# Expert teams in threes: overflow products divided over two real teams

## What was changed

Teams are taken in threes: two real ones, a and b, and one overflow team, o. The eight steps of a and b in `up` carry the four of o, one after every second step. The gather serves three teams: twelve evacuations (eight of the real columns, four of the overflow columns, with 128 columns to a matmul) in place of eight. The overflow rows have a buffer `xgo` of their own; some small tiles move or grow. Four gathers in place of six. The last team is now an overflow team.

```diff
-TEAM_ORDER = [0, 1, 2, 8, 3, 9, 4, 10, 5, 11, 6, 7]
+TEAM_ORDER = [0, 1, 8, 2, 3, 9, 4, 5, 10, 6, 7, 11]
...
+    for d in range(TRIPLES):
+        three = TEAMS[3 * d:3 * d + 3]
+        yield from ((tile, c) for team in three for c in range(4) for tile in team)
+        yield from ((tile, c) for team in three for c in (4, 5) for tile in team)
...
+    xgo = ar("xgo", [P, TEAM, DT, CAP])
...
-            for i in range(8):
-                n = g * 8 + i
-                bank = 2 + i % 2
+            for i in range(12):
+                n = g * 12 + i
...
+                per, cols = (2, slice(0, T)) if i < 8 else (4, slice(T, T + P))
...
             for c in range(4):
                 up_step(p, c)
-                if p + 1 in OVER_TEAMS:
-                    up_step(p + 1, c)
+                if c % 2:
+                    up_step(p // 3 * 3 + 2, p % 3 * 2 + c // 2)
...
-        for p in range(len(TEAMS)):
-            if p in OVER_TEAMS:
-                down(p - 1)
-                turn(p)
-                gather(p // 2 + 1)
-                combine(p - 1)
-                down(p)
-            else:
-                up(p)
-                if p % 2 and p // 2 + 1 < TILE_GROUPS:
-                    gather(p // 2 + 1)
-                if p and p - 1 not in OVER_TEAMS:
-                    down(p - 1)
-                turn(p)
-                if p:
-                    combine(p - 1)
-        down(len(TEAMS) - 1)
+        for d in range(TRIPLES):
+            a, b, o = 3 * d, 3 * d + 1, 3 * d + 2
+            up(a)
+            turn(a)
+            if d:
+                combine(a - 1)
+            up(b)
+            down(a)
+            turn(b)
+            combine(a)
+            down(b)
+            turn(o)
+            if d + 1 < TRIPLES:
+                gather(d + 1)
+            combine(b)
+            down(o)
         combine(len(TEAMS) - 1)
```

More of the change, by code:

```diff
@@ L41 @@
 GROUP = 2 * TEAM
-TILE_GROUPS = (TILES + GROUP - 1) // GROUP
+TRIPLES = N_EXP // GROUP
 PICK_AT = 27
-TEAM_ORDER = [0, 1, 2, 8, 3, 9, 4, 10, 5, 11, 6, 7]
+TEAM_ORDER = [0, 1, 8, 2, 3, 9, 4, 5, 10, 6, 7, 11]
 TEAMS = [tuple(t for t in range(TEAM * q, TEAM * q + TEAM) if t < TILES) for q in TEAM_ORDER]
-assert len(TEAMS) == 2 * TILE_GROUPS
-OVER_TEAMS = [p for p, team in enumerate(TEAMS) if team[0] >= N_EXP]
-assert all(p % 2 and p - 1 not in OVER_TEAMS for p in OVER_TEAMS)
+assert len(TEAMS) == 3 * TRIPLES
 RING = 8
@@ L67, in expert_stream @@
 def expert_stream():
-    for p, team in enumerate(TEAMS):
-        yield from ((tile, c) for c in range(4) for tile in team)
-        if p and p - 1 not in OVER_TEAMS:
-            yield from ((tile, c) for c in (4, 5) for tile in TEAMS[p - 1])
-        if p in OVER_TEAMS:
-            yield from ((tile, c) for c in (4, 5) for tile in team)
-    yield from ((tile, c) for c in (4, 5) for tile in TEAMS[-1])
+    for d in range(TRIPLES):
+        three = TEAMS[3 * d:3 * d + 3]
+        yield from ((tile, c) for team in three for c in range(4) for tile in team)
+        yield from ((tile, c) for team in three for c in (4, 5) for tile in team)
 EXPERT = [tc for tc in expert_stream() if tc[0] < N_EXP]
@@ L227, in build @@
                  ("gofs", [P, len(TEAMS)]), ("xe", [P, N_OVER, 32]), ("xf", [P, N_OVER, 32]), ("eid", [P, N_OVER]),
-                 ("pk", [P, 2, T]), ("pk2", [P, 2, P]), ("g2", [P, 16]), ("gg", [P, 16])]:
+                 ("pk", [P, 2, 3 * P]), ("g2", [P, 16]), ("gg", [P, 16])]:
+        if n == "ot":
+            OT = ar.at
         R[n] = ar("R_" + n, s)
@@ L231, in build @@
     live = ar("R_live", [P, N_OVER], mybir.dt.int32)
+    R["pk2"] = sb("R_pk2", [P, 2, P], at=OT)
+    R["pg"] = sb("R_pg", [P, 2, P], at=OT + 1024)
+    xgo = ar("xgo", [P, TEAM, DT, CAP])
     assert ar.at <= END
@@ L238, in build @@
     for n, s, dt in [("ysb", [P, D], F32), ("s", [P, T], F32), ("hid", [P, T], F32), ("hT", [P, 2, P], F32), ("gT", [P, 2, T], F32),
-                     ("pg", [P, 2, P], F32),
-                     ("pick_at", [P, 2, GROUP * CAP], F32R)]:
+                     ("pick_at", [P, 2, 3 * P], F32R)]:
         X[n] = ar("X_" + n, s, dt)
@@ L435, in over_buf, with over @@
         return over_lo[:, a, :] if a < 2 else over_hi[:, a - 2, :]
+    def over(p):
+        return p % 3 == 2
     def up_bank(p):
-        return 1 if p in OVER_TEAMS else 0
+        return 1 if over(p) else 0
     def turn_bank(p):
-        return 0 if p in OVER_TEAMS else 2
+        return 0 if over(p) else 2
     def taken(tile, c):
@@ L906, in gather @@
             pe.wait_ge(pick_ready, g + 1)
-            if g == 1:
-                pe.wait_ge(gT_ready, 1)
-            for i in range(8):
-                n = g * 8 + i
-                bank = 2 + i % 2
+            for i in range(12):
+                n = g * 12 + i
                 if n >= 2:
                     pe.wait_ge(xg_ready, n - 1)
-                for j in range(2):
-                    t = 2 * i + j
-                    o = acc[:, bank, j * T:(j + 1) * T]
+                per, cols = (2, slice(0, T)) if i < 8 else (4, slice(T, T + P))
+                width = cols.stop - cols.start
+                for j in range(per):
+                    t = per * i + j if i < 8 else per * (i - 8) + j
+                    o = acc[:, 2 + i % 2, j * width:(j + 1) * width]
                     for h in range(2):
-                        mm(o, xt_hi[:, h, t * P:(t + 1) * P], pick_at[:, h, :], h == 0, False)
-                        last = mm(o, xt_lo[:, h, t * P:(t + 1) * P], pick_at[:, h, :], False, h == 1)
+                        mm(o, xt_hi[:, h, t * P:(t + 1) * P], pick_at[:, h, cols], h == 0, False)
+                        last = mm(o, xt_lo[:, h, t * P:(t + 1) * P], pick_at[:, h, cols], False, h == 1)
                 last.then_inc(xg_done, 1)
@@ L927, in arrive @@
                 return ring[:, ring_of(i), :]
-            pe.wait_ge(over_in[a], 16 * (OVER_TEAMS.index(p) * 6 + c) + 16)
+            pe.wait_ge(over_in[a], 16 * ((p // 3) * 6 + c) + 16)
             return over_buf(a)
@@ L935, in up_step @@
                 for a, tile in enumerate(team):
-                    last = mm(acc[a * CAP:(a + 1) * CAP, up_bank(p), :], xg[:, p % 2 * TEAM + a, 4 * c + j, :],
+                    last = mm(acc[a * CAP:(a + 1) * CAP, up_bank(p), :], (xgo[:, a, 4 * c + j, :] if over(p) else xg[:, p % 3 * TEAM + a, 4 * c + j, :]),
                               w[a][:, j * 512:(j + 1) * 512], c == 0 and j == 0, c == 3 and j == 3)
@@ L940, in up @@
         def up(p):
-            pe.wait_ge(xg_ready, 8 * (p // 2) + 8)
+            pe.wait_ge(xg_ready, 12 * (p // 3) + 12)
             if p:
                 pe.wait_ge(hid_ready, p)
-                pe.wait_ge(gT_ready, p)
+                if p % 3 == 0:
+                    pe.wait_ge(gT_ready, p)
             for c in range(4):
                 up_step(p, c)
-                if p + 1 in OVER_TEAMS:
-                    up_step(p + 1, c)
+                if c % 2:
+                    up_step(p // 3 * 3 + 2, p % 3 * 2 + c // 2)
         def down(p):
@@ L968, in turn @@
                 pe.wait_ge(gT_ready, p)
-            if p % 2 and p not in OVER_TEAMS and p // 2 + 1 < TILE_GROUPS:
-                pe.wait_ge(xg_ready, 8 * (p // 2) + 16)
             for c in range(2):
@@ L974, in turn @@
             for h in range(2):
-                last = pe.transpose(acc[0:rows, turn_bank(p), T + h * P:T + (h + 1) * P], X["pg"][:, h, 0:rows], ident[:])
+                last = pe.transpose(acc[0:rows, turn_bank(p), T + h * P:T + (h + 1) * P], R["pg"][:, h, 0:rows], ident[:])
             last.then_inc(turn_done, 1)
@@ L1511, in rows_in @@
         def rows_in(g):
[L1512 to L1515, removed]
+            for i in range(12):
+                act.wait_ge(xg_done, g * 12 + i + 1)
+                if i < 8:
+                    fn(xg[:, :, 2 * i:2 * i + 2, :].rearrange("p a t c -> p t a c"),
+                       acc[:, 2 + i % 2, :].rearrange("p (t a c) -> p t a c", t=2, a=GROUP), ACT.Copy).then_inc(xg_ready, 1)
+                else:
+                    fn(xgo[:, :, 4 * i - 32:4 * i - 28, :].rearrange("p a t c -> p t a c"),
+                       acc[:, 2 + i % 2, :].rearrange("p (t a c) -> p t a c", t=4, a=TEAM), ACT.Copy).then_inc(xg_ready, 1)
         def rows_out(p):
@@ L1526, in over_load @@
         def over_load(d, c):
-            team = TEAMS[OVER_TEAMS[d]]
+            team = TEAMS[3 * d + 2]
             if c:
@@ L1531, in over_load @@
             elif d:
-                act.wait_ge(*taken(TEAMS[OVER_TEAMS[d - 1]][-1], 5))
+                act.wait_ge(*taken(TEAMS[3 * d - 1][-1], 5))
             for a, tile in enumerate(team):
@@ L1545, in _, with silu @@
         over_load(0, 0)
[L1546 to L1551, removed]
+        def silu(p):
+            rows = CAP * len(TEAMS[p])
+            act.wait_ge(*taken(TEAMS[p][-1], 3))
             if p:
@@ L1554, in _ @@
```

(40 more changed lines are left out.)

## The computation

```python
for e in range(32):                       # model width 2048, hidden width 256
    rows = tokens_that_chose(e)           # any number up to 256
    h = silu(x[rows] @ w1[e]) * (x[rows] @ w3[e])
    out[rows] += gate[rows, e] * (h @ w2[e])
```

## Baseline

| | |
|---|---|
| median of 3 runs | 3409.93 us (3401.33 to 3418.19) |
| profiled execution, own time / span | 3416.85 / 3415.1 us |
| busy: PE, PEld, DVE, ACT, POOL | 88%, 75%, 36%, 35%, 49% of the span |
| chain that ended last | PE 66%, DMA 12%, DVE 10%, ACT 6% |
| chain: DMA of the ring's chunks | 6% of the span |
| loads `ring<-in_moe` | 192 of 1024 KB, median 10.5 us from issue to landing |
| idle of PE for the ring, up products / down products | 69.6 / 22.6 us |

### Its profile

One profiled execution on the slowest core, in us unless ns is written; L12 is line 12 of the kernel. 1 busy time (PEld: TensorE's weight loads), 2 busy tenths in 40 slices (PEclk: granted clock), 3 DMA queues, 4 the chain that ended last, 5 costly groups with the idle time before them and its releaser, 6 DMA issues.

```text
span 3415.1 us, 55179 instructions
## 1 busy us (share of the span) xinstructions
PE 3017.7 (88%) x21774; PEld 2553.0 (75%) x21774; DVE 1236.5 (36%) x1869; ACT 1188.8 (35%) x1352; POOL 1682.9 (49%) x1274
## 2 busy tenths in 40 slices
PE   6999889998998999577888689888899988989999
PEld 1677678987998888433444278788789988879998
DVE  1477721123452232412222133366611234432335
ACT  1222342433544322201111045455544344444343
POOL 0000067676866766000000039644479976559898
PEclk8999999999999999789999799889999999889999
DMA  9433347475444768299778935332235543325444
GB/s 399 172 116 104 104 154 289 161 273 211 161 147 143 277 258 308 102 414 386 296 297 335 412 148 189 135 112 102 102 137 185 183 152 128 108 107 185 162 163 147
DMA packets 98636, 679.90 MB, mean 199 GB/s; under 512 B 11584, under 2 KB 15424, under 8 KB 16832
## 3 DMA queue, kind: packets, MB, share of 16 engines
q1 hardware_dynamic: 83088, 602.97, 47.1%
q10 hardware_dynamic: 15408, 74.85, 5.8%
HBM read 770.05 MB, written 2.10 MB: 226 GB/s over the span
## 4 chain that ended last, share of the span: by engine, by line
PE 66%; DMA 12%; DVE 10%; ACT 6%; issue 3%; POOL 2%; ACTq 1%; SPq 1%; DVEq 0%; POOLq 0%
PE acc L561 52%; PE wk L561 11%; DMA ring<-in_moe 6%; DMA side_buf<-in_ada 3%; DMA stage<-in_ada 2%; PE acc L633 2%; ACT w_hi L1231 2%; POOL w_lo L543 2%; ACT L1231 1%; DVE yl L1777 1%; DMA stage<-in_main 1%; DVE C_z L1780 1%; SPq L493 1%; DVE C_sm L1777 1%; ACT hb L1231 0%
## 5 line engine op out<-in xcount | busy, mean ns | idle before, releaser
L543 POOL TENSOR_TENSOR w_lo<-stage,w_hi 128x512 fp32r<-128x512 f32 x1268 | 1675.7, 1357 | 1683.3 <-ACT w_hi L1231 1015.8
L561 PE MATMUL acc<-xh,w_hi 128*128 128x256 f32 x3568 | 904.2, 292 | 14.1 <-DVE xl L1777 11.8
L561 PE MATMUL acc<-xl,w_hi 128*128 128x256 f32 x3568 | 891.7, 289 | 0.0
L561 PEld LDWEIGHTS acc<-xh,w_hi 128*128 128x128 f32 x3568 | 707.2, 198 | 55.6 <-issue 39.9
L561 PEld LDWEIGHTS acc<-xl,w_hi 128*128 128x128 f32 x3568 | 706.3, 198 | 0.6
L1231 ACT ACTIVATE w_hi<-stage 128x2048 fp32r<-128x2048 f32 x317 | 604.2, 1907 | 47.7 <-DMA stage<-in_main 47.6
L561 PE MATMUL acc<-xh,w_lo 128*128 128x256 f32 x3568 | 482.5, 289 | 2.0 <-POOL w_lo L543 2.0
L561 PEld LDWEIGHTS acc<-xh,w_lo 128*128 128x128 f32 x3568 | 457.7, 197 | 5.8 <-POOL w_lo L543 2.4
L561 PE MATMUL acc<-h,stage 128*128 128x256 f32 x1024 | 233.7, 385 | 2.9 <-ACT h L1231 2.9
L561 PEld LDWEIGHTS acc<-h,stage 128*128 128x128 f32 x1024 | 194.1, 192 | 38.5 <-issue 12.8
L1231 ACT ACT_TABLE_LOAD x151 | 193.7, 1283 | 49.0 <-PE acc L561 27.6
(11 more groups left out here) (472 smaller groups left out, 3970.9 us busy)
## 6 DMA issues: line engine op xcount, KB each, us to landing
stage<-in_main SPq DMA_DIRECT2D x317, 1024.0 KB, 4.8
ring<-in_moe SPq DMA_DIRECT2D x192, 1024.0 KB, 10.5
side_buf<-in_ada ACTq DMA_DIRECT2D x64, 1024.0 KB, 5.0
over_lo<-in_moe ACTq DMA_DIRECT2D x48, 1024.0 KB
over_hi<-in_moe ACTq DMA_DIRECT2D x42, 1024.0 KB
stage<-in_ada SPq DMA_DIRECT2D x32, 1024.0 KB, 8.4
stage<-in_sb SPq DMA_DIRECT2D x32, 1024.0 KB, 4.9
x<-in_x ACTq DMA_DIRECT2D x1, 2048.0 KB, 12.8
```

Of the source, the lines that this page charges most:

```text
L543: last = pool.tensor_tensor(w_lo[:, k % 2, cs], stage[:, k, cs], w_hi[:, k, cs].bitcast(F32), ALU.subtract)
L561: return pe.matmul(o, w, r, start=start, stop=stop)
```

## On the chip

Slower: a run takes 1.3% more time than it did.

The kernel became slower: 3459.1 us median (3448.77 to 3466.51) against 3413.3 us before, a ratio of 1.0128 with a 95% interval of 1.0105 to 1.015. The span of the profiled execution grew from 3415.1 to 3455.4 us, by 40.3 us.

The account below looks back on a forecast made before the run. The expert stage was taken as bound by the ring's queue between real teams and by TensorE's absence from the ring beside overflow teams. 3410 + 7 + 13 was given as about 3429 us, 8 in 10 between 3402 and 3450.

Parts of the forecast that it names:

- 7 us in the time in which the ring is read: Expert stage, first up product to last ring step: 552 us after the change against 545 before, 7 us more.
- 13 us behind it: End of the expert stage: combine, overflow down and another combine follow the last ring step, some 13 us more, partly filled by loads.
- TensorE away from the ring for 35 to 39 us: End of a triple: turn, gather, combines, downs, small waits and next step take 35 to 39 us; eight buffers cover 16.
- 4 to 8 us for the gather's overflow part: Gather at a triple's end: overflow columns add 4 to 8 us to 7.88, estimated as half the columns.
- 145 us for a triple and 107 us for the last one: Expert stage: three triples of about 145 us, 107 for the last and 10 at the start give 552 us.
- the 10 us of the forecast: Ring's queue in the expert stage: a set of four chunks needs about 10 us at the measured rate.
- the row that was taken for the last ring step: End of the stage before the change: next stage's weights are converted 14 us after the supposed last ring step.
- The other side that was named: Expert stage: gather's overflow part and small waits hide, clock stays full, triple 130 us, kernel about 3385; faster by over 0.5%: 0.14.

## Afterwards

### Why the prediction was wrong

The forecast had the right direction: 3429 us and slower as the likeliest, with a range up to 3450 us. The kernel took 3459.1 us against 3413.3 us before. Two costs were added up in the forecast, 7 us in the time in which the ring is read and 13 us behind it, 20 us in all (3410 + 20 is 3430, not 3429). Measured were 45.8 us between the medians and 40.3 us between the two profiled executions, 33.5 us of them in the expert stage, 13.5 more than the 20.

**The main cause.** In the expert stage (first gather product to first square of the next stage, 569.5 us before, 603.0 us after) two pieces of overflow work lie open, each in its place. Up to the end of the last step that reads the ring (the eight buffers through which the real teams' weights stream, four chunks to a step), the stage grew by 16.4 us, from 558.9 to 575.3 us. There it is the overflow part of the gather: it takes 7.1 us of a gather of 15.0 us, where a gather took 7.88 us before, and makes the stretch longer in which TensorE gives no buffer back. The gathers that stand on the chain of waits took 41 us before (five of six) and take 61 us after (four). With that part's products left out this stretch took 557.1 us. Behind the last ring step the stage grew by 17.1 us, from 10.6 to 27.7 us. There it is the last overflow team, which now comes behind the last real one: with it left out this end took 11.0 us. With both left out the stage took 566.6 us, about as long as before with all the work in it. The kernel before does such overflow work too, and it was left out of the kernel after alone; that it cost less before is read from the traces and was not tested.

**Right: a triple (two real teams and an overflow team) ends with TensorE away from the ring for 35 to 39 us, of which eight buffers cover 16.** Measured were 38.6 us, of which the queue ran on for 16.7, and a standstill of the queue of about 22 us at a DMA share of 0.11 in 25 us. The forecast of 4 to 8 us for the gather's overflow part held too, at 7.1.

**Wrong in size: 145 us for a triple and 107 us for the last one.** The term was built on a queue that runs through ten sets of four chunks and stands still only at the end. Measured from the end of a triple's first step to that of the next it was 146.4, 149.1 and 147 us, and 112.2 us in the last one up to the end of its last ring step: 12.7 us more than forecast in the sum. A set at the full rate of some 424 GB/s takes the 10 us of the forecast. But over a period of 149.1 us the queue's share is 0.82, which leaves some 27 us idle: 22 at the end, and most of the rest in two places inside, where the share is 0.70 for 10 us (1622 to 1632 and 1685 to 1695 us); the forecast had about 3 us there.

**Wrong in size: the row that was taken for the last ring step.** In the trace of before the step at 1969.79 us is the last but one. The stretch from the first up product to the end of the last ring step, which this triple sum was compared with, was therefore 548 us and not 545, and the end of the stage grew by 17.1 us and not by 13. In the sum the two slips of this row cancel to within a us, so that the 13.5 us that were missing are nearly all the 12.7 us of the triples. The kind of cost was right: combine and the overflow team's down steps follow the last ring step, and little of them hides.

**Where the expected gain went.** The hope was to put overflow work into TensorE's waits for the ring. In part it went there: with the last overflow team left out, the stretch from the last gather to the last ring step fell by 3.7 us only, though four up steps of some 3.6 us each were gone. But taken together these waits grew, from 92.2 to 122.7 us (up products 69.6 to 90.5, down products 22.6 to 32.2). At the end of a triple TensorE is away for longer than the eight buffers take to fill, the queue stands still, and TensorE then waits for loads that could only start when it came back: 6.7 and 4.6 us before its third and fourth ring step. Moving the gather to an earlier place in the triple split the standstill of 22 us into 16 and 7.5 us and left the period at 149.2 us. With no more than four loads under way at a time the loads landed as before, and the period was 149.1 us. So moving the gather to that place does not mend it, and the loads of two sets do not hold each other up.

**Not forecast: time outside the stage.** Of the 40.3 us between the two profiled executions, 6.8 lie elsewhere: 4.3 in an attention stage near the end (243.2 us at a granted clock of 0.90 before, 247.5 us at 0.88 after, the same 1516 products), 5.4 in the last 100 us, where four multiplications on VectorE took 13.29 us in place of 9.12, and -2.9 in the rest. The change touches none of these instructions. Why their times moved is not shown, and neither is where the 5.5 us lie by which the medians differ more than the profiled executions.

**The other side that was named** was a triple of 130 us, if the gather's overflow part and the small waits hid and the clock stayed full. Neither hid. At the ends of the triples the clock was full (1.00 in those windows), but over the ring's time it was 0.90 before and after.

**Still open.** Whether the narrow form of the gather (products of 128 columns), rather than its overflow columns as such, costs much of the 18 us that leaving it out gave back: with one wide product of 384 columns the stage took only 4.5 us less, and there ScalarE's evacuations, 660 ns to four products, took about as long as the products.

### What to carry to other kernels

Spreading TensorE's work over a stage that waits for a queue pays only as far as the buffers reach: for every stretch in which no buffer is given back, compare its length with the time that the buffers free at its start take to fill, and do not go by the sums of busy time. Cutting such a stretch in two need not help: here the first of the two found fewer free buffers, and the standstill was as long in all. Cutting products into fewer columns need not cut their time, so look at the spacing of their starts before pricing them by columns. And look at what comes last: the work placed behind the last transfer lengthened the end of this stage by 17.1 us, and little of it hid. Make sure, too, that the row taken for the last step is the last one.

### What the runs showed of the hardware

A product of 128 columns cost nearly as much as one of 256. The timeline of the kernel after (start us, length us), first two products of 256 columns in a row, then two of 128:

```profile
1421.07 0.28 PE L563 MATMUL acc<-X_pick_at,xt_lo 128*128 128x256 f32 x1
1421.19 0.28 PE L563 MATMUL acc<-X_pick_at,xt_hi 128*128 128x256 f32 x1
...
1430.04 0.27 PE L563 MATMUL acc<-X_pick_at,xt_lo 128*128 128x128 f32 x1
1430.15 0.27 PE L563 MATMUL acc<-X_pick_at,xt_hi 128*128 128x128 f32 x1
```

Averaged over the first gather, the starts of the narrow ones are 111 ns apart and those of the wide ones, at the full clock, 119 ns; each has weights of its own, 128 by 128. The Trainium skill, in "TensorE: Matmul & The Clock Gate", section "LDWEIGHTS (loading the stationary operand)", puts a weight load at its columns divided by 1.2, in ns, which gives an estimate of 107 ns for 128 columns. The spacing of 111 ns agrees with a load that sets the pace of the narrow products; no run here took the loads away.

Two sets of four loads of 1 MB that TensorE set off some 3.5 us apart on one queue landed one behind the other: the steps that waited for them began 9.95 us apart (1597.41 and 1607.36 us). With no more than four loads under way they began 9.95 us apart too, and as long after the gather's start to within 0.2 us. The queue moved 336 GB/s over the first period from gather to gather in the one case and 335 in the other.

The same 1516 products of the later attention stage took 218 us at a granted clock of 0.98 in the two kernels without the last overflow team, and 241 to 248 us at 0.88 to 0.91 in the others that were looked at, a mix of the two levels, 1.2 and 2.4 GHz. These kernels differ only hundreds of microseconds earlier; the rows do not show what decided.
